# Plain f32 products in place of three half-precision passes in a streaming encoder with product-key experts, on one core

## The chip, the cores and the metric

The kernel runs on 1 core of one Trainium2 chip. The metric is the device time of one execution in microseconds (us), as a median of the runs. Times inside an execution come from one profiled run.

## What is computed

One step of a two-layer encoder over 544 positions: 512 of a prompt and 32 of a sample stream, width 1024, all in f32. Cut to what matters:

```python
for l in range(2):
    sh1, sc1, g1, sh2, sc2, g2 = split(silu(c) @ w_ada[l] + b_ada[l])
    h = rmsnorm(x) * (1 + sc1) + sh1
    if l % 2 == 0:       # h @ w_in -> GLU + depthwise conv w31 + LayerNorm + silu | causal pools; concat @ w_out
        y = mix_even(h)
    else:                # [Bg|Cg|xt] = h @ w_in;  (Bg * conv3(Cg * xt)) @ w_out
        y = mix_odd(h)
    x = x + g1 * y
    h = rmsnorm(x) * (1 + sc2) + sh2
    x = x + g2 * peer(h)
y = rmsnorm(x)

def peer(h):             # 8 heads, top 16 of 128 x 128 experts with one neuron each
    q = h @ wq           # scores of two halves against k1, k2; top 16 of each; top 16 of the sums
    act = gelu(u[eidx] . h)
    return sum(g * act * v[eidx])
```

The expert stage is computed densely: all 16,384 rows of u are multiplied with h, the result passes through gelu, is multiplied by a gate that is zero for experts that were not chosen, and then by v.

## The kernel before

Everything is feature-major: 128 partitions hold features, columns are the 544 positions, mostly taken as two halves of 272 (`COLS`). A weight comes in slots of 128 x 4096 f32 (2 MB).

**Split products.** A product with weights is not done in f32. A slot lands in `raw[lane]`, one of two buffers (ring slots 0 and 1). ACT writes its f16 high part, scaled by 32 or 1, to `parts[lane][:, 0]` (`high`, L1040), DVE the f16 remainder to `parts[lane][:, 1]` (`low`, L1445). The activation is split likewise: for the norms by DVE (L1426, L1428; L1515, L1517) into `HM` and `H16`, the mixers' outputs into `Z16`, the gated activations into `WT` (L1871, L1873). TensorE then makes three passes per product, high x high, high x low and low x high (`PASSES`). The products stand in `chunk_part` (L638, input projections), `project` (L626, output projections), `first_pair` (L729) and `queries` (L756), `u_block` (L790), `v_group` (L834) and `last_v_group` (L853). Readers scale the result back by 1/32.

**The stages of a layer.** Input projections (12 chunks of 128 features in layer 0, 24 in layer 1; in layer 0 interleaved with 24 adaLN slots, which `ada_rows` multiplies in f32 at L688, and with f32 taps of the convolution at L714), output projections, queries and scores (L769, f32), then U and V:

- U: 32 groups of 512 experts. `u_block` makes 128 experts by 544 positions over 8 chunks of features: 16 products, 48 instructions. ACT takes each block through gelu (L1264) into `ahead` in H, and SP stores a group to DRAM. Between the blocks stand the gates: DVE makes one-hot rows (L1822 to L1828), TensorE multiplies them in f16 (L820), ACT copies to a stage (L1286), SP stores to `gates_dram`.
- V: 32 groups. For each of 8 output chunks, `v_group` makes 8 products (24 instructions) from the group's weights and `WT`; DVE adds the result to ACC (L1879). Between its adds DVE prepares the next group: multiplies activations by gates (L1869), splits them, and makes the low part of the next weights. A hardware loop of 15 turns holds two groups.

**What sets the order.** Each engine's program is written out by hand. Counting semaphores join them: `mm_done` counts TensorE's results, `act_read` and `dve_read` their readers, `split[lane]` the finished weight splits. SP loads the next slot into `raw[lane]` when `split[lane]` says that the last was split, so a raw buffer is free again before TensorE has used the weights. PSUM holds four results of two banks.

The norms' column sums (`half_sums`, L668) multiply squares by a matrix of ones in f32, 272 columns each: 8 of them in the norms with odd number, 2 in the others. The product itself:

```python
for k in range(KD):
    for n, (pu, ph) in enumerate(PASSES):
        for half in range(2):
            mm = pe.matmul(ps_halves(u)[:, half, :], parts[lane][:, pu, k * 512 + j * P:k * 512 + (j + 1) * P],
                           H16[:, k, half, ph, :],
                           start=(k == n == 0), stop=(k == KD - 1 and n == 2))
```

Of the kernel before, what the change touches and what calls it, by code (L numbers as in the profile page):

```python
# [26 lines left out]
ALU = mybir.AluOpType  # L27
# [6 lines left out]
P = 128  # L34
D = 1024
# [18 lines left out]
U_SCALE, W_SCALE = 32.0, 16.0  # L54
# [13 lines left out]
BEFORE = ((5, 4), (5 + GROUPS + 6, 4 + GROUPS + 6))  # L68
# [154 lines left out]
def ada_buffer(s):  # L223

    if s < EARLY:
        return FIRST_SLOTS.index(s), None
    i = s - EARLY
    if i in (2, 3):
        return 2 + i, None
    if i < FREE_FROM:  # L230
        return (0, 1, 4, 5)[i % 4], s - 4
    if i < LAST_FREE:
        return (0, 6, 4, 5)[i % 4], s - 4 if i > FREE_FROM else None
    return (4, 0)[i % 2], s - (4, 3, 2, 2, 2, 2)[i - LAST_FREE]
# [7 lines left out]
def _schedule():  # L242
# [5 lines left out]
    for l in range(LAYERS):  # L248
        if l == 0:
            use += FIRST_USES + 2  # L250
            act += POOL_AT - 1
        else:
            use += 4 * IN_SLOTS[l]
            act += KD
# [17 lines left out]
def build(nc, xT, vectors, state_a, state_b, state_c, w_pool, keys, whole_w, split_w, U, V,  # L272
          out_y, out_ap, out_as, out_bp, out_bs, out_cp, out_cs, gates_dram, act_dram, x_dram):
    with ExitStack() as ctx:
# [10 lines left out]
        Z16 = ACCF[:, :].bitcast(F16).rearrange("p (s k t) -> p s k t", s=2, k=KD)  # L285
# [27 lines left out]
        def vecs(name):  # L313
# [18 lines left out]
        ada_at = [part(7008, SLOT), part(12448, SLOT), ring[:, 1, :], ring[:, 3, :],  # L332
                  H[:, :, :].rearrange("p k t -> p (k t)")[:, 0:SLOT], ring[:, 1, :], ring[:, 0, :]]
# [40 lines left out]
        HM = [a.bitcast(F16).rearrange("p (s k t) -> p s k t", s=2, k=KD) for a in (ACCF[:, :], part(8768, KD * T))]  # L374

        H16 = X[:, :, :].rearrange("p k t -> p (k t)").bitcast(F16).rearrange("p (k b s t) -> p k b s t", k=KD, b=2, s=2)
        ahead = H[:, :, :].rearrange("p (a j) t -> p a j t", a=2)
        AB = part(0, 2, 4, T)
        GB = arena[:, 4352:4352 + 2 * T * 8]
        WT = part(13056, 2 * 4 * T).bitcast(F16).rearrange("p (g s j t) -> p g s j t", g=2, s=2, j=4)  # L380

        raw = [ring[:, i, :] for i in range(2)]
        parts = [ring[:, 2 + i, :].bitcast(F16).rearrange("p (s n) -> p s n", s=2) for i in range(2)]
# [8 lines left out]
        ada_in = [sem(f"ada_in{i}") for i in range(7)]  # L392
        early_high, early_split = sem("early_high"), sem("early_split")
        rows_done, rows_read, turn_done, turn_read = (sem(x) for x in "rows_done rows_read turn_done turn_read".split())
        pooled, z_made, z_high = sem("pooled"), sem("z_made"), sem("z_high")
# [7 lines left out]
        raw_in = [sem(f"raw_in{i}") for i in range(2)]  # L403
        high_made = [sem(f"high_made{i}") for i in range(2)]
        split = [sem(f"split{i}") for i in range(2)]
# [3 lines left out]
        hm_high, hm_split = sem("hm_high"), sem("hm_split")  # L409
        h_high, h_split, wf_ready, w_high = sem("h_high"), sem("h_split"), sem("wf_ready"), sem("w_high")  # L410
# [5 lines left out]
        g_in, w_ready, acc_zero = sem("g_in"), sem("w_ready"), sem("acc_zero")  # L416
# [8 lines left out]
        PASSES = ((0, 0), (0, 1), (1, 0))  # L425
# [14 lines left out]
        @block.sync  # L440
        def _(sp):
            def load_ada(s):

                i, before = ada_buffer(s)
                if before is not None:
                    sp.wait_ge(rows_done, before + 1)
                sp.dma_start(ada_at[i], whole_w[s]).then_inc(ada_in[i], 16)

            def load_raw(lane, src, n):

                if n is not None:
                    sp.wait_ge(split[lane], n)
                sp.dma_start(raw[lane], src).then_inc(raw_in[lane], 16)

            def group_of(source, l, group):
                return source[l, group] if isinstance(group, int) else \
                    source[l, bass.ds(group, 1)].rearrange("o p n -> (o p) n")

            sp.dma_start(vec[:, :], vectors).then_inc(vec_in, 16)
            sp.dma_start(X[:, :, :], xT).then_inc(x_in, 16)  # L460
            view = gates_dram.rearrange("p g t e -> g p (t e)")
            for l in range(LAYERS):
                if l == 0:
                    for n, s in enumerate(FIRST_SLOTS):
                        if n == 2:
                            load_raw(0, split_w[0], None)
                        load_ada(s)
                    sp.wait_ge(rows_done, FIRST_SLOTS.index(1) + 1)
                    load_raw(1, split_w[1], None)
                    load_ada(EARLY)  # L470
                    load_ada(EARLY + 1)
                    load_raw(0, split_w[2], 1)
                    sp.wait_ge(hm_split, KD)
                    load_ada(EARLY + 2)
                    sp.wait_ge(split[1], 1)
                    for s in range(EARLY + 3, EARLY + LAST_FREE):
                        if s == EARLY + FREE_FROM:
                            sp.wait_ge(split[0], 2)
                        load_ada(s)
                    sp.wait_ge(rows_done, 15 + 1)  # L480
                    load_raw(1, whole_w[2 * ADA_SLOTS + 1], None)
                    load_ada(EARLY + LAST_FREE)
                    sp.wait_ge(rows_done, 17 + 1)
                    load_raw(0, whole_w[2 * ADA_SLOTS], None)
                    for s in range(EARLY + LAST_FREE + 1, 2 * ADA_SLOTS):
                        load_ada(s)
                    for lane in range(2):
                        load_raw(lane, split_w[3 + lane], 3 - lane)
                    sp.wait_ge(turn_done, TURNS)
                    q_slot = 5  # L490
                else:
                    for i in range(IN_SLOTS[1] + 4):
                        if i < IN_SLOTS[1]:
                            src = split_w[7 + ODD_ORDER[i]]
                        elif i < IN_SLOTS[1] + 2:
                            src = whole_w[2 * ADA_SLOTS + 2 + i - IN_SLOTS[1]]
                        else:
                            src = split_w[7 + i - 2]
                        load_raw(i % 2, src, BEFORE[0][i % 2] + GROUPS + i // 2)
                    q_slot = 7 + IN_SLOTS[1] + 2  # L500
                sp.dma_start(keyT[:, :, :], keys[l]).then_inc(keys_in, 16)
                for h in range(2):
                    sp.wait_ge(dve_read, RESIDUAL[l][h])
                    sp.dma_start(x_dram.rearrange("p (k t) -> p k t", k=KD)[:, :, COLS[h]], X[:, :, COLS[h]]).then_inc(x_stored, 16)
                for lane in range(2):
                    load_raw(lane, split_w[q_slot + lane], BEFORE[l][lane] - 1)
                for lane in range(2):
                    load_raw(lane, U[l, lane], BEFORE[l][lane])

                def u_turn(m):  # L510

                    lane = m % 2
# [1534 lines left out]
```

## Time and profile before

| | us |
|---|---|
| median of 2 runs | 3641.69 (3641.66 to 3641.72) |
| profiled execution, span from first to last instruction | 3636.0 |
| PE busy | 3598.7 |
| PE weight loads (beside PE) | 3018.5 |
| DVE busy | 2610.5 |
| ACT busy | 1019.2 |
| POOL busy | 11.9 |

The profiled execution has no time of its own but its span; the median of the runs is 5.7 us above it. Stages in us from the span's start: layer 0's input projections and adaLN 0 to 181, output projections, norm and queries to 338, U 338 to 1118, V to 1823, layer 1's projections to 2067, queries to 2129, U to 2908, V and the end to 3636.

### The profile page before, as it was taken

The page shows a single profiled execution, that of the slowest core. Times are in us where ns is not written, and L with a number is a line of the kernel's source. Part 1 is how long each engine was busy: PE and PEld are TensorE (multiplying, and loading weights), DVE is VectorE, ACT ScalarE, POOL GpSimd, SP SyncE. Part 2 cuts the span into 40 slices and gives each one's busy share as a digit, 9 for nine tenths or more (in the row PEclk, how much of TensorE's full clock was granted, in tenths as well). Part 3 has the DMA queues.
Part 4 walks back from the last instruction along what each step waited for, and adds up shares of the span by engine and source line. Part 5 has one row for each costly group of instructions (what it writes and reads, how often), then busy time and mean ns, then how long its engine had stood idle before and what let it go on. Part 6 is the DMA issues. An engine that isn't in the chain of part 4 may idle for free.

```text
span 3636.0 us, 73149 instructions
## 1 busy us (share of the span) xinstructions
PE 3598.7 (99%) x31876; PEld 3018.5 (83%) x31876; DVE 2610.5 (72%) x4124; ACT 1019.2 (28%) x948; POOL 11.9 (0%) x34
## 2 busy tenths in 40 slices
PE   8999999999999999999999999999999999999998
PEld 5588888888888888888888888888888888888887
DVE  5979556566656888888865885575566488888887
ACT  4243334334331111111132433333333311111111
POOL 0000000000000000000000000000000000000000
PEclk9999999999999999999999999999999999999999
DMA  9822436455567444555323224454564765445551
GB/s 376 350 107 77 160 146 232 153 189 195 182 224 276 190 190 190 195 200 199 130 93 108 92 109 154 162 200 172 185 220 154 271 244 199 190 190 194 199 201 38
DMA packets 201131, 667.26 MB, mean 184 GB/s; under 512 B 11984, under 2 KB 157536, under 8 KB 157664
## 3 DMA queue, kind: packets, MB, share of 16 engines
q1 hardware_dynamic: 195504, 663.68, 49.1%
q8 instruction: 166, 2.72, 0.3%
q10 hardware_dynamic: 5392, 0.56, 0.1%
q14 instruction: 37, 0.30, 0.0%
q0 software_dynamic: 32, 0.01, 0.0%
HBM read 514.72 MB, written 149.49 MB: 183 GB/s over the span
## 4 chain that ended last, share of the span: by engine, by line
PE 91%; DVE 5%; DMA 3%; ACT 1%; issue 0%; SPq 0%; DVEq 0%; ACTq 0%
PE PS L834 38%; PE PS L790 37%; PE PS L638 5%; PE PS L820 3%; PE PS L756 3%; PE PS L729 1%; PE PS L626 1%; PE PS L688 1%; DMA arena<-gates_dram 1%; DVE ring L1445 1%; PE PS L853 1%; DMA ring<-whole_w 1%; DMA arena<-act_dram 1%; ACT ring L1040 0%; DVE X L1436 0%; PE PS L769 0%
## 5 line engine op out<-in xcount | busy, mean ns | idle before, releaser
L790 PE MATMUL PS<-X,ring 128*128 128x272 f16 x12288 | 1436.9, 279 | 2.4 <-ACT arena L1236 2.4
L834 PE MATMUL PS<-arena,ring 128*128 128x272 f16 x11904 | 1380.7, 279 | 5.8 <-DVE ring L1445 5.8
L790 PEld LDWEIGHTS PS<-X,ring 128*128 128x128 f16 x12288 | 1198.9, 98 | 221.1 <-issue 2.9
L834 PEld LDWEIGHTS PS<-arena,ring 128*128 128x128 f16 x11904 | 1165.3, 98 | 221.2 <-issue 6.4
L1445 DVE SCALAR_TENSOR_TENSOR ring<-ring 128x4096 f16<-128x4096 f32 x148 | 654.7, 4424 | 544.4 <-ACT ring L1040 535.8
L1040 ACT ACTIVATE ring<-ring 128x4096 f16<-128x4096 f32 x148 | 535.1, 3615 | 1179.3 <-PE PS L834 1141.6
L1879 DVE TENSOR_TENSOR ACC<-PS,ACC 128x544 f32<-128x544 f32 x496 | 351.5, 719 | 205.6 <-PE PS L834 205.6
L1264 ACT ACTIVATE H<-PS 128x544 f32<-128x544 f32 x256 | 159.9, 625 | 976.3 <-PE PS L790 976.3
L1869 DVE TENSOR_TENSOR arena<-arena 128x544 f32<-128x544 f32 x256 | 292.4, 1142 | 48.9 <-DMA arena<-act_dram 48.9
L1873 DVE TENSOR_TENSOR arena<-arena 128x544 f16<-128x544 f32 x256 | 185.8, 726 | 8.7
L756 PE MATMUL PS<-X,ring 128*128 128x272 f16 x1152 | 139.0, 281 | 3.9 <-DVE ring L1445 3.9
L1286 ACT COPY ACC<-PS 128x1024 f32<-128x1024 f32 x136 | 131.4, 1016 | 23.4 <-PE PS L820 23.4
L820 PE MATMUL PS<-arena 128*128 128x128 f16 x2176 | 136.4, 218 | 0.0
L756 PEld LDWEIGHTS PS<-X,ring 128*128 128x128 f16 x1152 | 113.3, 99 | 25.3 <-DVE ring L1445 4.3
L820 PEld LDWEIGHTS PS<-arena 128*128 128x128 f16 x2176 | 130.5, 97 | 2.6
L1822 DVE TENSOR_TENSOR arena<-pairs,arena 128x2048 f16<-128x2048 f16 x68 | 83.2, 1223 | 67.4 <-PE PS L820 67.1
L1871 DVE CAST arena<-arena 128x544 f16<-128x544 f32 x256 | 113.7, 444 | 8.8
L638 PE MATMUL PS<-arena,ring 128*128 128x272 f16 x960 | 111.4, 279 | 0.0
L638 PEld LDWEIGHTS PS<-arena,ring 128*128 128x128 f16 x960 | 93.9, 98 | 17.4
L626 PE MATMUL PS<-ACC,ring 128*128 128x272 f16 x768 | 89.8, 279 | 0.7 <-DVE ACC L1658 0.7
L626 PEld LDWEIGHTS PS<-ACC,ring 128*128 128x128 f16 x768 | 75.1, 98 | 15.0 <-DVE ACC L1658 1.0
L1828 DVE TENSOR_TENSOR arena<-arena 128x2048 f16<-128x2048 f16 x68 | 83.0, 1220 | 0.0
(189 smaller groups left out, 1800.5 us busy)
## 6 DMA issues: line engine op xcount, KB each, us to landing
ring<-U SPq DMA_DIRECT2D x64, 2048.0 KB, 10.5
ring<-V SPq DMA_DIRECT2D x64, 2048.0 KB, 7.6
act_dram<-H SPq DMA_DIRECT2D x64, 1088.0 KB, 5.0
gates_dram<-ACC SPq DMA_DIRECT2D x68, 1024.0 KB, 5.3
arena<-gates_dram SPq DMA_DIRECT2D x32, 2176.0 KB, 9.5
arena<-act_dram SPq DMA_DIRECT2D x64, 1088.0 KB, 5.1
ring<-split_w SPq DMA_DIRECT2D x17, 2048.0 KB, 7.6
arena<-whole_w SPq DMA_DIRECT2D x11, 2048.0 KB, 11.9
```

Source lines behind the costliest of these rows:

```text
L626: mm = pe.matmul(ps_halves(u)[:, c, :], parts[i // 2][:, pw, at:at + P], Z16[:, ph, k, COLS[h]], start=(start and n == 0 and k == ks[0]), ...
L638: mm = pe.matmul(ps_halves(u)[:, half, :], parts[lane][:, pw, k * 512 + m * P:k * 512 + (m + 1) * P], HM[l][:, ph, k, COLS[half]], start=( ...
L756: mm = pe.matmul(ps_halves(u)[:, half, :], parts[lane][:, pw, k * 512 + c % 4 * P:k * 512 + (c % 4 + 1) * P], H16[:, k, half, ph, :], star ...
L790: mm = pe.matmul(ps_halves(u)[:, half, :], parts[lane][:, pu, k * 512 + j * P:k * 512 + (j + 1) * P], H16[:, k, half, ph, :], start=(k == ...
L820: mm = pe.matmul(ps(u, 1024)[:, i * P:(i + 1) * P], E2[:, buf, b, :, e], G1[:, buf, n, b, :, e], start=(n == 0), stop=(n == 1))
L834: mm = pe.matmul(ps_halves(u)[:, half, :], parts[lane][:, pv, j * D + c * P:j * D + (c + 1) * P], WT[:, grp, pw, j, half * HALF:(half + 1) ...
L1040: act.activation(parts[lane][:, 0, :], raw[lane], ACT.Copy, scale=scale).then_inc(high_made[lane], 1)
L1264: act.activation(dst.rearrange("p (b c) -> p b c", b=2), ps_halves(u), ACT.Gelu_apprx_tanh, scale=1.0 / U_SCALE).then_inc(act_read, 1)
L1445: dve.scalar_tensor_tensor(out=parts[lane][:, 1, :], in0=raw[lane], scalar=scale, in1=parts[lane][:, 0, :], op0=ALU.mult, op1=ALU.subtract ...
L1869: dve.tensor_tensor(a, a, gate, ALU.mult).then_inc(wf_ready, 1)
L1873: dve.tensor_tensor(WT[:, grp, 1, j, :], a, WT[:, grp, 0, j, :], ALU.subtract).then_inc(w_ready, 1)
L1879: dve.tensor_tensor(acc, ps_halves(u), acc, ALU.add).then_inc(dve_read, 1)
```

## The change

All weight products become single f32 products: `matmul` with the f32 slot as stationary and the f32 activation as moving operand. `PASSES`, `high`, `low`, the splits of activations, the scaling by 32 and their semaphores go. The ring becomes four whole slots in turn: slot n of the kernel's weights lands in `ring[:, n % 4]`, and SP loads it when TensorE is through with slot n - 4 (`used_up`, a value of `mm_done`). The modulated norm is written by ACT to its place (ACC, arena or H) without DVE, `ahead` moves from H to X, and ACT waits for the stores of X before the first gelu. The V loop holds four groups in 7 turns. SP's program stands behind TensorE's in the file, and in the U stage a group's gate stores are issued before its weight transfer.

```diff
-U_SCALE, W_SCALE = 32.0, 16.0
+W_SCALE = 16.0
...
-        ada_at = [part(7008, SLOT), part(12448, SLOT), ring[:, 1, :], ring[:, 3, :],
-                  H[:, :, :].rearrange("p k t -> p (k t)")[:, 0:SLOT], ring[:, 1, :], ring[:, 0, :]]
+        ada_at = [part(7008, SLOT), part(12448, SLOT), ring[:, 2, :], ring[:, 3, :],
+                  H[:, :, :].rearrange("p k t -> p (k t)")[:, 0:SLOT], ring[:, 0, :]]
...
-            def u_block(lane, j):
+            def u_block(n, j):
 
                 u = begin("act")
                 for k in range(KD):
-                    for n, (pu, ph) in enumerate(PASSES):
-                        for half in range(2):
-                            mm = pe.matmul(ps_halves(u)[:, half, :], parts[lane][:, pu, k * 512 + j * P:k * 512 + (j + 1) * P],
-                                           H16[:, k, half, ph, :],
-                                           start=(k == n == 0), stop=(k == KD - 1 and n == 2))
+                    for half in range(2):
+                        mm = pe.matmul(ps_halves(u)[:, half, :], ring[:, n % RING, k * 512 + j * P:k * 512 + (j + 1) * P],
+                                       H[:, k, COLS[half]], start=(k == 0), stop=(k == KD - 1))
                 mm.then_inc(mm_done, 1)
+                spent(n)
...
-                        for n, (pv, pw) in enumerate(PASSES):
-                            for half in range(2):
-                                mm = pe.matmul(ps_halves(u)[:, half, :], parts[lane][:, pv, j * D + c * P:j * D + (c + 1) * P],
-                                               WT[:, grp, pw, j, half * HALF:(half + 1) * HALF],
-                                               start=(j == n == 0), stop=(j == 3 and n == 2))
+                        for half in range(2):
+                            mm = pe.matmul(ps_halves(u)[:, half, :], ring[:, n % RING, j * D + c * P:j * D + (c + 1) * P],
+                                           WT[:, q % 2, j, COLS[half]], start=(j == 0), stop=(j == 3))
...
+            def load(n, src):
+
+                if n >= RING:
+                    sp.wait_ge(mm_done, used_up[n - RING])
+                sp.dma_start(ring[:, n % RING, :], src).then_inc(ring_in[n % RING], 16)
...
                 for tile in ROUTE:
                     for i in range(SPAN[tile]):
                         for j in range(4):
                             for s in gate_steps(tile, i, j):
                                 if s % 2:
                                     spill(tile, s // 2)
+                        u_turn(m)
                         store_act(m)
                         m += 1
...
-            def high(lane, scale):
-
-                lanes[lane].n += 1
-                act.wait_ge(raw_in[lane], lanes[lane].at() * 16)
-                act.wait_ge(mm_done, w.use.at())
-                act.activation(parts[lane][:, 0, :], raw[lane], ACT.Copy, scale=scale).then_inc(high_made[lane], 1)
...
+                act.wait_ge(x_stored, 32 * (l + 1))
...
-            def low(lane, scale):
-
-                lanes[lane].n += 1
-                dve.wait_ge(high_made[lane], lanes[lane].at())
-                dve.scalar_tensor_tensor(out=parts[lane][:, 1, :], in0=raw[lane], scalar=scale, in1=parts[lane][:, 0, :],
-                                         op0=ALU.mult, op1=ALU.subtract).then_inc(split[lane], 1)
...
-                def weigh(a, gate, grp, j):
-
-                    wf.n += 1
-                    dve.tensor_tensor(a, a, gate, ALU.mult).then_inc(wf_ready, 1)
-                    dve.wait_ge(wf_ready, wf.at())
-                    dve.tensor_copy(WT[:, grp, 0, j, :], a).then_inc(w_high, 1)
-                    dve.wait_ge(w_high, wf.at())
-                    dve.tensor_tensor(WT[:, grp, 1, j, :], a, WT[:, grp, 0, j, :], ALU.subtract).then_inc(w_ready, 1)
+                def weigh(slot, lane, j):
+
+                    gate = GB[:, slot * T * 8:(slot + 1) * T * 8].rearrange("p (t e) -> p t e", e=8)[:, :, 4 * lane + j]
+                    dve.tensor_tensor(WT[:, lane, j, :], AB[:, lane, j, :], gate, ALU.mult).then_inc(w_ready, 1)
```

On TensorE, in the first U stage around the first prompt tile's turn and gates (L810 and L811 are the turn of the picks, L820 the gates), before:

```order
L790 MATMUL PS<-X,ring 128x272 x816
L810 MATMUL PS<-ident,stat 128x128 x2
L811 MATMUL PS<-ident,stat 128x128
L790 MATMUL PS<-X,ring 128x272 x192
L820 MATMUL PS<-arena 128x128 x32
L790 MATMUL PS<-X,ring 128x272 x48
```

and now (L635 is `u_block`, L655 and L656 the turn, L665 the gates):

```order
L635 MATMUL PS<-H,ring 128x272 x272
L655 MATMUL PS<-ident,stat 128x128 x2
L656 MATMUL PS<-ident,stat 128x128
L635 MATMUL PS<-H,ring 128x272 x64
L665 MATMUL PS<-arena 128x128 x32
L635 MATMUL PS<-H,ring 128x272 x16
```

Each product of a block stands once where it stood three times, and nothing else moves. The counts are of products in the program.

On DVE, between the last gates' one-hot rows and the V loop, the first group's activations are gated; before (behind the first multiplication's split):

```order
L1869 TENSOR_TENSOR arena<-arena 128x544
L1871 CAST arena<-arena 128x544
L1873 TENSOR_TENSOR arena<-arena 128x544
L1869 TENSOR_TENSOR arena<-arena 128x544
L1871 CAST arena<-arena 128x544
L1873 TENSOR_TENSOR arena<-arena 128x544
L1869 TENSOR_TENSOR arena<-arena 128x544
L1871 CAST arena<-arena 128x544
L1873 TENSOR_TENSOR arena<-arena 128x544
L1445 SCALAR_TENSOR_TENSOR ring<-ring 128x4096
```

and now (L1686 to L1692 make the one-hot rows, L1724 is `weigh`):

```order
L1686 TENSOR_TENSOR arena<-pairs,arena 128x2048
L1689 TENSOR_TENSOR arena<-pairs,arena 128x2048
L1691 TENSOR_TENSOR arena<-arena 128x2048
L1692 TENSOR_TENSOR arena<-arena 128x2048
L1724 TENSOR_TENSOR arena<-arena 128x544 x4
```

Four multiplications are left; the eight splitting operations and the low part of the weights are gone from this place.

## Rows read from the trace of the kernel before

**Rows 1.** The page's head: span, and TensorE's busy time.
```profile
span 3636.0 us, 73149 instructions
PE 3598.7 (99%) x31876; PEld 3018.5 (83%) x31876; DVE 2610.5 (72%) x4124; ACT 1019.2 (28%) x948; POOL 11.9 (0%) x34
```

**Rows 2.** TensorE's groups by form: count, busy us, mean ns, idle before them.
```profile
L790 PE MATMUL PS<-X,ring 128*128 128x272 f16 x12288 | 1436.9, 279 | 2.4 <-ACT arena L1236 2.4
L834 PE MATMUL PS<-arena,ring 128*128 128x272 f16 x11904 | 1380.7, 279 | 5.8 <-DVE ring L1445 5.8
...
L729 PE MATMUL PS<-arena,ring 128*128 128x272 f16 x192 | 22.7, 279 | 1.0 <-DVE arena L1428 1.0
...
L790 PEld LDWEIGHTS PS<-X,ring 128*128 128x128 f16 x12288 | 1198.9, 98 | 221.1 <-issue 2.9
...
L769 PEld LDWEIGHTS PS<-keyT,arena 128*128 128x128 f32 x256 | 30.7, 192 | 0.5
```

**Rows 3.** The chain that ended last: start us, us, what.
```profile
431.81 94.52 PE PS L790 x816
...
1076.55 15.41 DMA arena<-gates_dram
1092.37 11.59 DMA arena<-act_dram
1117.83 691.12 PE PS L834 x5952
```

**Rows 4.** Three stretches: length, then busy us by engine; clock, DMA share, GB/s.
```profile
0.00:91.00 91.00, 80.27 (x593) 52.18 (x594) 53.26 (x75) 37.37 (x62) 3.34 (x30) 0.94 0.91 376
91.00:181.00 90.00, 87.42 (x603) 49.67 (x602) 84.05 (x115) 22.85 (x40) 0.00 (x0) 1.00 0.88 353
...
1118.00:1823.00 705.00, 705.00 (x6074) 595.03 (x6073) 588.00 (x671) 117.80 (x38) 1.07 (x2) 1.00 0.50 191
```

**Rows 5.** TensorE's timeline at the ends of both V stages: start us, us.
```profile
1822.69 3.83 PE L668 MATMUL PS<-H,ones 128*128 128x272 f32 x16
1826.35 8.50 PE L853 MATMUL PS<-arena,ring 128*128 128x272 f16 x72
...
3611.05 3.83 PE L668 MATMUL PS<-H,ones 128*128 128x272 f32 x16
3614.72 8.50 PE L853 MATMUL PS<-arena,ring 128*128 128x272 f16 x72
```

**Rows 6.** TensorE's timeline in the first query stage.
```profile
251.19 1.95 PE L769 MATMUL PS<-keyT,arena 128*128 128x128 f32 x16
252.98 5.72 PE L756 MATMUL PS<-X,ring 128*128 128x272 f16 x48
...
280.91 7.40 PE L756 MATMUL PS<-X,ring 128*128 128x272 f16 x48 [1.96 <-DVE ring L1445]
```

**Rows 7.** Groups of DVE and ACT by form.
```profile
L1445 DVE SCALAR_TENSOR_TENSOR ring<-ring 128x4096 f16<-128x4096 f32 x148 | 654.7, 4424 | 544.4 <-ACT ring L1040 535.8
L1879 DVE TENSOR_TENSOR ACC<-PS,ACC 128x544 f32<-128x544 f32 x496 | 351.5, 719 | 205.6 <-PE PS L834 205.6
L1869 DVE TENSOR_TENSOR arena<-arena 128x544 f32<-128x544 f32 x256 | 292.4, 1142 | 48.9 <-DMA arena<-act_dram 48.9
...
L1040 ACT ACTIVATE ring<-ring 128x4096 f16<-128x4096 f32 x148 | 535.1, 3615 | 1179.3 <-PE PS L834 1141.6
```

**Rows 8.** The waits of TensorE: us in total, times, longest.
```profile
PE PS L834 <- DVE ring L1445: 5.8, 2, 3.3
PE PS L688 <- DMA ring<-whole_w: 4.0, 1, 4.0
PE PS L756 <- DVE ring L1445: 3.9, 2, 2.0
...
PE PS L638 <- DVE ACC L1517: 1.2, 4, 0.6
```

**Rows 9.** The page's list of DMA issues: KB each, us to landing.
```profile
ring<-U SPq DMA_DIRECT2D x64, 2048.0 KB, 10.5
```

More of the change, by code:

```diff
@@ L624, in project, with chunk_part @@
                         at = k * 512 + (2 * i + c) % 4 * P
-                        for n, (pw, ph) in enumerate(PASSES):
-                            mm = pe.matmul(ps_halves(u)[:, c, :], parts[i // 2][:, pw, at:at + P], Z16[:, ph, k, COLS[h]],
-                                           start=(start and n == 0 and k == ks[0]), stop=(stop and n == 2 and k == ks[-1]))
+                        mm = pe.matmul(ps_halves(u)[:, c, :], ring[:, (n + i // 2) % RING, at:at + P], ACC[:, k, COLS[h]],
+                                       start=(start and k == ks[0]), stop=(stop and k == ks[-1]))
                 return mm
-            def chunk_part(u, l, lane, c, ks, ready=None):
+            def chunk_part(u, l, n, c, ks, ready=None):
                 m = c % 4
@@ L635, in chunk_part, with project_chunk @@
                         ready(k)
[L636 to L639 removed]
+                    for half in range(2):
+                        mm = pe.matmul(ps_halves(u)[:, half, :], ring[:, n % RING, k * 512 + m * P:k * 512 + (m + 1) * P],
+                                       IN[l][:, k, COLS[half]], start=(k == 0), stop=(k == KD - 1))
                 return mm
[L642 removed]
+            def project_chunk(l, n, c):
                 u = begin("act" if l == 0 or KD <= c < 2 * KD else "dve")
[L645 to L649 removed]
+                chunk_part(u, l, n, c, range(KD)).then_inc(mm_done, 1)
+                spent(n)
             def column_sums(u, src, ks, chunks, semaphore, value, gap=0):
@@ L716, in conv_taps, with first_pair @@
                 return mm
-            def first_pair(norm, i, h, of, sums=None):
+            def first_pair(norm, n, i, h, src, sums=None):
                 u = begin("act")
@@ L851, in pair @@
                             at = j * D + (2 * i + c) * P
-                            for n, (pv, pw) in enumerate(PASSES):
-                                mm = pe.matmul(ps_halves(u)[:, c, :], parts[1][:, pv, at:at + P], WT[:, 1, pw, j, COLS[h]],
-                                               start=(j == n == 0), stop=(j == 3 and n == 2))
+                            mm = pe.matmul(ps_halves(u)[:, c, :], ring[:, last % RING, at:at + P], WT[:, 1, j, COLS[h]],
+                                           start=(j == 0), stop=(j == 3))
                     mm.then_inc(mm_done, 1)
@@ L1202, in _ @@
                     store_state(out_cs, EC[:, :, EC_W - EC_PAD:EC_W])
-                    for c in range(KD):
-                        w.take("dve")
-                        act.wait_ge(dve_read, w.dve.at())
-                        act.copy(Z16[:, 0, c, :], BG[:, c, :]).then_inc(z_high, 1)
-                        if c % 4 == 3:
-                            high(c // 4, 1.0)
+                    w.take("dve", KD)
                 first = w.dve.n + 1
@@ L1307, in _ @@
                         gelu(ahead[:, m % 2, j, :])
-                    high(m % 2, 1.0)
-                w.take("dve", KD)
-                with loop(act, BODIES - 1, *w.steps(dve=16), (lanes[0], 1), (lanes[1], 1)):
-                    for lane in range(2):
-                        high(lane, 1.0)
-                        w.take("dve", KD)
+                w.take("dve", KD * (GROUPS - 1))
                 last = l + 1 == LAYERS
-                if not last:
-                    high(0, U_SCALE)
                 load_root()
@@ L1940, in _ @@
                 last_pair(1, 0)
-                if not last:
-                    low(0, U_SCALE)
                 last_pair(2, 0)
```

631 lines of the change are left out of this document (257 added, 374 removed).

## The prediction

> **What bounds the kernel now.** I read the head of the page first: the span is 3636.0 us and the multiplying side of TensorE (PE) is busy in 3598.7 us of it [rows 1]. So little but PE can set the time, and the first question is what PE is busy with. The matmul groups kept apart by shape answer it: nine groups are half-precision products with a 128x128 stationary and 272 columns, from 12,288 instructions down to 192 (the two largest and the smallest stand in [rows 2]). Their counts add up to 28,608 instructions and their busy times to 3340.7 us. Each instruction is one of three passes of a product, so there are 28,608 / 3 = 9,536 products (the code gives the same: 4,096 each in the two U stages and V stages together, 1,344 in projections and queries). Everything else on PE (gates, scores, adaLN rows, sums, taps) is in neither part of the change and keeps its form.
>
> The mean of one in a group, 279 ns, is the time from start to end of a pipelined instruction, not what it costs in a row of them. For that I take long stretches of the chain of waits: 816 in 94.52 us is 115.8 ns each, 5,952 in 691.12 us is 116.1 ns [rows 3]. I take 115.9 ns. 272 columns at 2.4 GHz are 113.3 ns, so the array runs at its streaming rate at the upper clock, with 2.6 ns on top. Neither the splitting on DVE and ACT nor the transfers hold it up: in the first V stage (1118 to 1823) PE is busy in all 705.00 us, at a granted clock of 1.00, beside 588.00 us of DVE [rows 4].
>
> **The price of an f32 product.** No f32 product with a weight from the ring and 272 columns stands in the trace, but its twin does: the norm's column sums at L668, 128x128 stationary, 272 columns, f32. The timeline has them back to back among half-precision ones: 16 instructions from 1822.69 until the next group begins at 1826.35, 3.66 us or 228.75 ns each [rows 5]; the same place in the second layer has 3.67 us for 16, 229.4 ns [rows 5]. I take 229.0. And there are two PE instructions for each product: a half_sums call of the odd norms is 8 matmuls in the code and 16 rows here. 229.0 is 2 x 113.3 + 2.4, so each instruction streams its columns twice: four passes where the split had three. A product costs 458.0 ns in place of 3 x 115.9 = 347.7.
>
> The twin has one weakness: its stationary is always the matrix of ones. The scores at L769 load a new f32 stationary for each product: 16 instructions from 251.19 until 252.98, 112 ns each at 128 columns (106.7 ns for two streams) [rows 6]. Loading a fresh f32 stationary thus fits within 112 ns, and 229 ns leave it covered. Bounds for an instruction: 228.75 from below and 229.4 + 0.6 (what the longer stretch of V costs over U, doubled) = 230.0 from above. On 19,072 instructions that is 4363 to 4387 us.
>
> Before: 28,608 x 115.9 = 3315.7 us. After: 19,072 x 229.0 = 4367.5 us. Difference +1051.8 us, and nearly all of it lies on the path, since PE is what the end is made of.
>
> **What the change removes beside it.** On DVE the low parts of the weights, 654.7 us at 4424 ns each, and on ACT the high parts, 535.1 us [rows 7], and on DVE the two operations that split the gated activations after their multiplication, which stays at 1.142 us [rows 7]. All this runs beside PE, and PE waited for it only as the list of waits says: 5.8 us for the weights at the two starts of V, 3.9 us for the weights of a query slot, 1.2 us for the first split activations [rows 8]: 10.9 us, which go. After one of these waits the clock fell: the 48 instructions at 280.91 took 7.40 us against 5.72 for the same 48 before it [rows 6], +1.7 us at the 1.2 GHz level after 1.96 us without work. That goes too. Together -12.6 us. What is late next at the V starts are the gates and activations, not the split: the last two U groups now last 2 x 64 x 0.458 = 58.6 us on PE, and the transfers before the first V product (15.41 and 11.59 us in the chain [rows 3]) and four multiplications of 1.142 us make 31.6 us. Covered.
>
> **What it moves and adds.** The weights' transfers are the same bytes, 2 MB each; a U one lands in 10.5 us [rows 9], and a group now takes PE 64 x 0.458 = 29.3 us. SP issues group m+4 when PE is through with group m, three groups or 88 us ahead: no wait. In the U stage SP now issues the gates' stores before the next weight transfer, and behind that weight transfer, which waits for PE, is queued the store of the activations; ACT needs that room two groups later, 29 us or more. The new wait on ACT for both stores of X stands before the first gelu, after the whole query phase of some 100 us. In V, activations are asked for two groups ahead of use, 29 us at least, and gates likewise. DVE's work per V group falls from 588.00 / 31 = 19.0 us [rows 4] to 8 x 0.719 + 4 x 1.142 = 10.3 us [rows 7], beside 29.3 us of PE. Each of these costs nothing under PE; uncovered, the dearest would be a whole weight transfer, 10.5 us, at a stage's start, four such starts: +42 us at most. From below they can bring no more than what is left of PE's idle time after the 10.9, 3636.0 - 3598.7 - 10.9 = 26.4 us.
>
> The place to doubt is layer 0's first 181 us. There the DMA moves 376 and 353 GB/s at 0.91 and 0.88 of its time, and DVE is busy in 84.05 of the second 90 us [rows 4]. PE's 192 products there grow by 192 x 0.1103 = 21.2 us, the bytes stay, and DVE gets lighter, so I let the growth count in full and the waits at nothing.
>
> **The sum.** 3636.0 + 1051.8 - 12.6 = 4675.2 us of span. The median of the runs is 3641.7, 5.7 us above the profiled span (start and end around it), so the median after is 4675.2 + 5.7 = 4680.9 us, about 4681, or 28.5% more.
>
> A rule of the Trainium skill speaks for a worse end. Its page "TensorE: Matmul & The Clock Gate", section "Part 3: Packing small matmuls — row/col tiling", says that a weight load overlaps with running matmuls only when it goes to another row group, and its section on fast weight load leaves f32 out of the fast path, which by its load formula is an estimate of 107 ns per load. Here every load fills all rows, and the rows at 115.8 and 112 ns show it hidden all the same; by the rule alone, and the page's figure, the sum would be some 2040 us higher.
>
> **Rivals.**
> Exposed loads. The f32 load of weights, listed at 192 ns in the trace against 98 for half precision [rows 2], cannot be hidden when stationaries come from the ring in a steady stream. Bounded by L769, where load and streaming together take 112 ns [rows 6], it would add at most 19,072 x 0.112 = 2136 us: 6816 us. Against it are the same rows and the 16 loads of L668. The Trainium skill's rule above is this rival.
> Transfers in layer 0. The landing places of the adaLN slots go from seven entries to six, and the ring's slot 1 is no longer among them, so that PE may wait there. If the stage stays at the DMA's rate with one exposed transfer of 9 to 12 us for each of three rotations: +27 to +36 us, and work at the fallen clock after it as much as another 20: 4708 to 4737 us. For it speak the two DMA shares, and 4.0 us of wait for whole_w [rows 8]; against it that PE asks for two slots every 11 us now instead of every 9.3.
> Faster, by instructions. If a product's time were set by what an instruction costs to load and start and not by its columns, 19,072 f32 instructions at the 112 ns of L769 would replace 28,608 at 115.9: 2136 against 3316 us, -1180, so about 2450 us. It decides wherever columns don't bind; the load of f16 at 98 ns against a rhythm of 115.8 makes it look possible. Against it stands L668, where 272 columns in f32 take 229 ns, twice what 128 take.
> A change that doesn't do what it says would leave three passes: no, the order of instructions has one product where three stood.
>
> **Chances.** Forecast as worked out (4650 to 4705): 0.84. Layer 0 or a stage's start waits: 0.12. Exposed loads, whole or in part: 0.03. Faster: 0.01. The range takes the forecast's bounds of the product (-5 and +19), of the waits (-26 and +42), and the transfer rival: 4645 to 4735. A change under 2% could hardly be told from none by this measurement; faster by more than that 0.01, within 0.01, slower 0.98.
>
> **What would show it.** The changed profile should have 19,072 f32 instructions of 272 columns in place of rows 2, 229 ns apart, still two per product; PE busy for 99% of a span near 4675; DVE down by some 920 us (654.7 and twice 31 x (19.0 - 10.3 - 4.4)) and ACT by 535; no wait for the ring in U and V; each U stage longer by 2048 x 0.1103 = 226 us, each V stage likewise. A rhythm above 235 ns would prove the price wrong, waits over 60 us in total the covers.

## The result and the profile after

The changed kernel takes 4682.84 us (two runs, 4682.68 and 4682.99) against 3641.69 us before: a ratio of 1.286, 95% interval 1.282 to 1.290, slower. The prediction said 4681, within 4645 to 4735. The profiled span is 4681.2 us.

The head of the page of the changed kernel answers to [rows 1]:

```profile
span 4681.2 us, 51979 instructions
PE 4657.0 (99%) x22340; PEld 3841.6 (82%) x22340; DVE 1644.7 (35%) x3334; ACT 483.1 (10%) x786; POOL 11.9 (0%) x34
```

PE executes 9,536 instructions fewer and is busy 1058.3 us longer. DVE loses 965.8 us of work and ACT 536.1 us, and but for the waits below none of that shows in the time.

TensorE's groups by form, answering to [rows 2] (U is now L635, V is L679, the queries are L601):

```profile
L635 PE MATMUL PS<-H,ring 128*128 128x272 f32 x8192 | 1895.3, 393 | 0.0
L679 PE MATMUL PS<-arena,ring 128*128 128x272 f32 x7936 | 1819.2, 392 | 2.2 <-ACT X L1210 2.2
L601 PE MATMUL PS<-H,ring 128*128 128x272 f32 x768 | 180.0, 392 | 0.0
```

Two f32 instructions stand where three half-precision ones stood: 8,192 for 12,288. The mean of one (393 ns) again tells only start to end. The rhythm is read from the chain that ended last, answering to [rows 3]:

```profile
520.19 124.72 PE PS L635 x544
...
1404.41 909.59 PE PS L679 x3968
```

124.72 us for 544 instructions is 229.3 ns each, 909.59 for 3,968 is 229.2 (predicted: 229.0). The waits of the changed TensorE that the profile puts down to a releaser, answering to [rows 8], are all in this list (15.3 of 24.2 us without work):

```profile
PE PS L501 <- ACT H L1077: 4.0, 1, 4.0
PE PS L534 <- DMA ring<-whole_w: 3.7, 1, 3.7
PE PS L501 <- ACT arena L994: 2.3, 1, 2.3
PE PS L679 <- ACT X L1210: 2.2, 2, 1.1
PE PS L544 <- ACT keyT L1040: 1.5, 2, 0.8
PE PS L718 <- POOL ones L1286: 1.0, 1, 1.0
PE PS L534 <- DMA arena<-whole_w: 0.6, 1, 0.6
```

Three things are to be seen. No wait is for the ring in U and V. The waits for DVE at the V starts, in the queries and in the projections are gone. And a smaller one has come out from behind: before the V loop PE waits for the readers of its last results (a drain), 1.1 us at each of two starts (L679 for ACT's last gelu), which the longer wait for the split had covered.

Three stretches, answering to [rows 4] (the third is the first V stage, now longer):

```profile
0.00:91.00 91.00, 81.64 (x410) 55.59 (x411) 32.36 (x57) 23.79 (x48) 3.35 (x30) 0.94 0.82 335
91.00:181.00 90.00, 89.91 (x506) 55.05 (x505) 67.50 (x94) 12.80 (x39) 0.00 (x0) 1.00 0.88 349
...
1404.00:2314.00 910.00, 909.59 (x3969) 754.18 (x3970) 310.20 (x371) 1.45 (x2) 0.00 (x0) 1.00 0.37 146
```

In the second stretch, the one that was to be doubted, PE is busy 89.91 of 90 us while the DMA works at 0.88 of its time. In V PE is busy all the time, beside 310.20 us of DVE work in 910 us. The first U stage with the wait behind it takes 1006.4 us (398.06 to 1404.41) in place of 779.5, 226.9 more where 226 was said.

The first theory was thus: a product costs its streams of columns, four for f32 and three for the split, and the splitting, the weight loads and the transfers are hidden in both kernels. The rivals to be told apart from it on the chip: that the cost is peculiar to f32 (an exposed weight load, or 4-byte operands); that the splitting had a price of its own; that the four-slot ring is what holds the new kernel together.

### The profile page after: what moved, and what is told of

Read it like the earlier page. It is cut to its first block, busy times and chain, and to the rows that moved or that the text cites. A ratio compares the mean times of both kernels' runs of the same rounds, so it can differ in the third digit from the quotient of the medians.

```text
span 4681.2 us, 51979 instructions
## 1 busy us (share of the span) xinstructions
PE 4657.0 (99%) x22340; PEld 3841.6 (82%) x22340; DVE 1644.7 (35%) x3334; ACT 483.1 (10%) x786; POOL 11.9 (0%) x34
## 4 chain that ended last, share of the span: by engine, by line
PE 99%; DMA 1%; DVE 0%; ACT 0%; SPq 0%; issue 0%; DVEq 0%
PE PS L635 40%; PE PS L679 39%; PE PS L486 5%; PE PS L601 4%; PE PS L665 3%; PE PS L475 3%; PE PS L574 2%; PE PS L698 1%; PE PS L534 1%; PE PS L615 1%; DMA ring<-whole_w 1%; DMA arena<-whole_w 0%; PE PS L513 0%; PE PS L560 0%; PE PS L501 0%; DVE H L1763 0%
## 5 line engine op out<-in xcount | busy, mean ns | idle before, releaser
L635 PE MATMUL PS<-H,ring 128*128 128x272 f32 x8192 | 1895.3, 393 | 0.0
L679 PE MATMUL PS<-arena,ring 128*128 128x272 f32 x7936 | 1819.2, 392 | 2.2 <-ACT X L1210 2.2
L635 PEld LDWEIGHTS PS<-H,ring 128*128 128x128 f32 x8192 | 1549.7, 190 | 314.7 <-issue 0.4
L679 PEld LDWEIGHTS PS<-arena,ring 128*128 128x128 f32 x7936 | 1507.7, 190 | 313.7 <-issue 3.1
L1210 ACT ACTIVATE X<-PS 128x544 f32<-128x544 f32 x256 | 159.7, 624 | 1643.7 <-PE PS L635 1643.7
L1724 DVE TENSOR_TENSOR arena<-arena 128x544 f32<-128x544 f32 x256 | 291.1, 1139 | 86.5 <-DMA arena<-act_dram 86.5
L1004 ACT ACTIVATE H<-X 128x544 f32<-128x544 f32 x32 | 20.9, 654 | 2050.0 <-DVE X L1368 2050.0
L1686 DVE TENSOR_TENSOR arena<-pairs,arena 128x2048 f16<-128x2048 f16 x68 | 83.2, 1224 | 349.2 <-PE PS L665 348.8
L601 PE MATMUL PS<-H,ring 128*128 128x272 f32 x768 | 180.0, 392 | 0.0
L601 PEld LDWEIGHTS PS<-H,ring 128*128 128x128 f32 x768 | 144.1, 190 | 28.2
L486 PE MATMUL PS<-arena,ring 128*128 128x272 f32 x640 | 146.8, 392 | 0.0
L486 PEld LDWEIGHTS PS<-arena,ring 128*128 128x128 f32 x640 | 121.6, 190 | 25.1
L665 PEld LDWEIGHTS PS<-arena 128*128 128x128 f16 x2176 | 130.5, 97 | 12.3
L665 PE MATMUL PS<-arena 128*128 128x128 f16 x2176 | 136.4, 218 | 0.0
L475 PE MATMUL PS<-ACC,ring 128*128 128x272 f32 x512 | 118.1, 393 | 0.0
L475 PEld LDWEIGHTS PS<-ACC,ring 128*128 128x128 f32 x512 | 97.2, 190 | 20.0
L486 PEld LDWEIGHTS PS<-ACC,ring 128*128 128x128 f32 x384 | 72.7, 192 | 22.9 <-issue 8.4
L486 PE MATMUL PS<-ACC,ring 128*128 128x272 f32 x384 | 91.5, 398 | 0.0
## 6 DMA issues: line engine op xcount, KB each, us to landing
ring<-U SPq DMA_DIRECT2D x64, 2048.0 KB, 10.3
```

Source lines behind the costliest of these rows:

```text
L475: mm = pe.matmul(ps_halves(u)[:, c, :], ring[:, (n + i // 2) % RING, at:at + P], ACC[:, k, COLS[h]], start=(start and k == ks[0]), stop=(s ...
L486: mm = pe.matmul(ps_halves(u)[:, half, :], ring[:, n % RING, k * 512 + m * P:k * 512 + (m + 1) * P], IN[l][:, k, COLS[half]], start=(k == ...
L601: mm = pe.matmul(ps_halves(u)[:, half, :], ring[:, n % RING, k * 512 + c % 4 * P:k * 512 + (c % 4 + 1) * P], H[:, k, COLS[half]], start=(k ...
L635: mm = pe.matmul(ps_halves(u)[:, half, :], ring[:, n % RING, k * 512 + j * P:k * 512 + (j + 1) * P], H[:, k, COLS[half]], start=(k == 0), ...
L665: mm = pe.matmul(ps(u, 1024)[:, i * P:(i + 1) * P], E2[:, buf, b, :, e], G1[:, buf, n, b, :, e], start=(n == 0), stop=(n == 1))
L679: mm = pe.matmul(ps_halves(u)[:, half, :], ring[:, n % RING, j * D + c * P:j * D + (c + 1) * P], WT[:, q % 2, j, COLS[half]], start=(j == ...
```

## The experiments

### A fourth half-precision pass

```diff
-        PASSES = ((0, 0), (0, 1), (1, 0))
+        PASSES = ((0, 0), (0, 1), (1, 0), (1, 1))
```

(and the last pass, not the third, closes a group)

> The kernel before with a fourth half-precision pass (low x low) in every product; nothing left out. Theory (a product costs its streams of 272 columns, the rest is hidden): 9,536 more instructions at 115.9 ns, +1105 us, 4747 us in all; each instruction keeps 115.9 ns. It should lie above the changed kernel (4682.8) by 9,536 x (463.6 - 458.4) = 50 us for the cheaper start of the f32 instruction and 13 us of waits. Rival (the change's cost is something peculiar to f32: its weight load at 190 ns, or the reading of 4-byte operands): four half-precision passes then need clearly less than one f32 product, under 4600 us.

Measured: 4725.88 us. It is 43.0 us above the changed kernel, where 50 and 13 were expected: the 13 us of waits are gone here too. The chain shows the rhythm unmoved:

```profile
522.22 126.03 PE PS L790 x1088
...
1413.57 919.42 PE PS L834 x7936
```

126.03 us for 1,088 is 115.84 ns. Four half-precision passes are 463.4 ns, an f32 product is 458.5 ns. The estimate was 21 us too high, in three parts by the profiles. PE's time without work fell by 10.0 us (37.3 to 27.3): the waits for the split go here as well, and the V starts are left with the same 1.1 us each. PE's busy time grew by 1098.1 us and not 1105. And the profiled execution before was some 4 us shorter than the median that the estimate started from. The rival that f32 has a peculiar cost falls. What the change cost is a fourth stream. f32 does it slightly cheaper, which fits two instructions with 2.4 to 2.6 ns beside their streams in place of four with 2.5.

### Narrow columns: the f32 weight load by itself

```diff
-                u = begin("act")
+                u, wide = begin("act"), 136 if n < V_AT[0] else 68
                 for k in range(KD):
                     for half in range(2):
-                        mm = pe.matmul(ps_halves(u)[:, half, :], ring[:, n % RING, k * 512 + j * P:k * 512 + (j + 1) * P],
-                                       H[:, k, COLS[half]], start=(k == 0), stop=(k == KD - 1))
+                        for a in range(0, HALF, wide):
+                            mm = pe.matmul(ps_halves(u)[:, half, a:a + wide], ring[:, n % RING, k * 512 + j * P:k * 512 + (j + 1) * P],
+                                           H[:, k, half * HALF + a:half * HALF + a + wide], start=(k == a == 0),
+                                           stop=(k == KD - 1 and a + wide == HALF))
```

> The changed kernel with U's products cut in narrower pieces, each with its own weight load: 4 x 136 columns in layer 0, 8 x 68 in layer 1. It measures the f32 weight load by itself. Theory (the load of some 112 ns per instruction runs beside the streaming and counts only where it is longer): layer 0's 8,192 instructions of 136 columns at 2 x 56.7 + 2.4 = 116 ns, stage +10 us; layer 1's 16,384 of 68 columns at 112 ns of load against 59 of streaming, +896 us; 5590 us in all. Rival (a part of the load stands exposed behind every instruction): layer 0's stage grows by 8,192/2 x (exposed part), +200 us for 50 ns, and layer 1's by thrice that besides.

Measured: 5581.1 us, 9 us from the estimate. TensorE's timeline has a long run of each width, 136 columns in layer 0 and 68 in layer 1:

```profile
520.49 126.24 PE L636 MATMUL PS<-H,ring 128*128 128x136 f32 x1088
...
2729.12 128.85 PE L636 MATMUL PS<-H,ring 128*128 128x68 f32 x1152
```

Together with the chain's 126.08 us for the first and 128.78 for the second (the timeline's length has the last instruction's own latency in it), an instruction of 136 columns takes 115.9 ns and one of 68 columns 111.8 ns. At 68 columns the two streams are only 56.7 ns, so something else sets 111.8 ns. It is not a price of every instruction: in the same trace 16 half-precision instructions of 128 columns, each with a load of its own, take 0.92 us, 57.5 ns each.

```profile
519.57 1.08 PE L667 MATMUL PS<-arena 128*128 128x128 f16 x16
520.49 126.24 PE L636 MATMUL PS<-H,ring 128*128 128x136 f32 x1088
```

What is left is something of the f32 instruction itself, and I take it to be its weight load, listed at 191 ns from start to end against 98 for half precision. At 136 columns 113.3 ns of streams cover it, and at 272, with 226.7 ns of them, it is covered twice over. The rival of the exposed load falls: a load that runs only after the streams would have made 136 columns cost 225 ns (113.3 and 111.8).

One limit of this run: the pieces of one product load the same slice of the ring again and again, 24,576 loads for 24,576 instructions of L636, so it prices the loads but not a change of the stationary at each one. For stationaries that change with every product the changed kernel itself is the witness, with its 229.2 ns.

The rule of the Trainium skill ("TensorE: Matmul & The Clock Gate", "Part 3: Packing small matmuls — row/col tiling") that a load overlaps only with matmuls of other row groups does not describe these runs, in which every load fills all rows and is hidden all the same. The load formula of the same page ("LDWEIGHTS (loading the stationary operand)") gives an estimate of 107 ns for 128 columns; the 111.8 ns measured here agree with that to 5%.

### Less splitting, all passes

```diff
-                        low(m % 2, U_SCALE)
+                        low(m % 2, U_SCALE, 256)
```

(`low` takes a number of columns; the same at the two places in V.)

> The kernel before with the low part of the weights of U and V made for 256 of 4096 columns only (the rest of the low parts is stale; all three passes are still made). It takes some 125 x 4.1 = 515 us of work off DVE. Theory (this work lies beside PE, which waits for it only at the two starts of V): -6 to -9 us, 3633 to 3636 us, PE's rhythm 115.9 ns as before. Rival (the splitting slows PE by contention for the memory, and its removal is worth more than its waits): -30 us or more.

Measured: 3633.95 us (3631.45 to 3634.75) against 3640.72 beside it, a ratio of 0.998, interval 0.997 to 0.999: some 7 us. Its page's head:

```profile
span 3631.9 us, 73149 instructions
PE 3596.1 (99%) x31876; PEld 3017.4 (83%) x31876; DVE 2129.8 (59%) x4124; ACT 1019.5 (28%) x948; POOL 11.9 (0%) x34
```

DVE has shed 481 us and PE 2.6. The waits at the V starts went from 5.8 to 2.2 us: the drain of 1.1 us at each start shows here as well. Of PE's 2.6 us, 1.5 stand in the first V loop, which takes 689.61 us here and 691.12 before [rows 3]. The kernel before has the shorter time too, in layer 1:

```profile
2907.70 689.61 PE PS L834 x5952
```

So its first V loop had no slower rhythm (both come to 115.9 ns but for those 1.5 us). PE had waited 3.33 us for the split there, and the clock was down for the start of the loop, as the kernel's windows show (0.63 granted):

```profile
1117.80:1122.00 4.20, 4.17 (x23) 2.99 (x24) 0.00 (x0) 2.01 (x1) 0.00 (x0) 0.63 0.62 193
```

In layer 1, behind a wait of 2.50 us, it did not fall (1.00 from 2907.7 on). Shorter waits and less busy time make 6.2 of the 7 us. The rival that the splitting slowed PE by 30 us or more falls: under three passes, the work that this run takes off DVE is worth its two waits and the clock behind one of them.

### Two passes, and two passes with less splitting

```diff
-        PASSES = ((0, 0), (0, 1), (1, 0))
+        PASSES = ((0, 0), (0, 1))
```

(and the second pass closes a group; the splitting is all still done)

> The kernel before without its third pass (low weights x high activations are left out of every product; the splitting is still done). Theory (PE's streams set the time, DVE is next): each U stage -2048 x 115.9 = -237 us, the projections and queries -156 us, but in V a group needs 19.0 us of DVE against 14.8 of PE, so V falls only from 705 to about 600 us each: 2805 us in all. Rival (the splitting never counts, PE alone sets the time even then): 3642 - 1105 = 2537 us.

Measured: 2973.26 us, 168 us more than my estimate and 436 us more than PE alone. PE alone no longer sets the time; DVE does, and in more places than the V stages that I had named. The largest waits of TensorE:

```profile
PE PS L834 <- DVE arena L1873: 170.9, 92, 2.3
PE PS L834 <- DVE ring L1445: 36.6, 2, 18.4
PE PS L790 <- DVE ring L1445: 29.8, 12, 9.6
PE PS L756 <- DVE ring L1445: 26.4, 6, 8.9
PE PS L810 <- DVE stat L1806: 15.3, 4, 3.8
PE PS L729 <- DVE ring L1445: 11.3, 2, 5.7
```

V with its last group took 595 us (910.5 to 1505.9) where I had 600, with DVE busy 553.29 of 565 us in its middle. What I had left out is the rest, read from the starts of the stages in both traces. The projections, norms and queries before the two U stages gave 34 us together and not 156 (the first U starts at 323.7 in place of 338.3). The U stages gave 193 and 218 us and not 237 each; in that is that PE stood 18.2 and 18.4 us at the V starts for a chain of multiplications, splits and low part that U's shorter last groups no longer cover. In such gaps the granted clock falls too: the mean is 0.954 here, 0.997 before.

> two_passes (third pass left out) with the low part of the weights of U and V made for 256 of 4096 columns only. two_passes took 2973 us, PE waiting 273 us or more for DVE. Theory (the splitting is a price as soon as PE has two passes): it falls by most of those waits, to 2650 us, against 2537 us for PE's streams alone. Rival (the waits come from the chain of high part, low part and products per buffer, of which ACT's 3.6 us stay, or from the transfers): above 2850 us.

Measured: 2751.50 us, 222 us less, and between theory and rival. The same shortening of DVE's low part that was worth 7 us under three passes is worth 222 under two. The 2650 were not reached, since the split of the activations stays (57.8 us of waiting for L1873), as do the low parts in the queries (26.9 us) and the V start's chain (28.4 us). Of the 222 us, 151 are time without work on PE and 71 are PE's busy time (2614.5 to 2543.3) on the same instructions, with the mean granted clock up from 0.954 to 0.975: so read, a third of the gain is clock that the gaps had cost.

### How far ahead the weights must be

In U, two groups or one group ahead in place of four:

```diff
-                for m in range(RING):
+                for m in range(2):
                     load(U_AT[l] + m, U[l, m])
...
-                    load(U_AT[l] + m + RING, expert_weights(l, m + RING))
+                    sp.wait_ge(mm_done, used_up[U_AT[l] + m])
+                    load(U_AT[l] + m + 2, expert_weights(l, m + 2))
...
```

(with 1 in place of 2 for one group ahead; the rest of V's first groups are loaded behind the last group of U)

> The changed kernel with U's weight transfers issued two groups ahead in place of four (the transfer for group m+2 waits until PE is through with group m). Theory (29 us of cover against some 10 us of transfer): 4683 us, within 5. Rival (the ring's depth is what keeps the new kernel from waiting): +100 us or more.

Measured: 4682.70 us, no difference from 4682.84. Four slots are more than f32 needs in U: a transfer issued two groups ahead has one group's 29 us of products to hide behind, and it lands in 10.2 us.

> The changed kernel with U's weight transfers issued one group ahead: PE starts group m+1 only when a transfer that was issued at the end of group m has landed. Theory: some 30 groups of each U stage expose 10.3 us, and PE's clock falls in such a gap, 2 to 3 us more: 60 x 12.5 = +750 us, 5430 us. Rival (the landing is shorter when nothing else is on the way): 60 x 6 = +360 us.

Measured: 5544.52 us, 114 us above my estimate. The list of waits and a piece of the timeline:

```profile
PE PS L635 <- DMA ring<-U: 690.1, 62, 14.0
PE PS L679 <- DMA ring<-V: 21.1, 2, 10.5
```
```profile
612.97 31.11 PE L635 MATMUL PS<-H,ring 128*128 128x272 f32 x128 [10.11 <-DMA ring<-U]
654.15 31.00 PE L635 MATMUL PS<-H,ring 128*128 128x272 f32 x128 [10.07 <-DMA ring<-U]
```

64 waits sum to 711 us, 11.1 each, where I had put 60 of 10.3. The 128 instructions behind a wait take 31.1 us in these rows and 31.0 to 32.7 elsewhere; without one, 29.3. PE's busy time in U grew from 1895.3 to 2042.1 us, 2.3 us per gap, while the granted clock's mean fell to 0.928. Part of each restart runs at the 1.2 GHz level: in the first 4.85 us behind the gap at 654.15 the mean granted is 0.70, then 1.00. 711 + 147 = 858 of the 862 us measured. So the rival, shorter landings, falls, and this is what the ring's cover is worth in U.

### Fewer streams: one pass in U and V

The experiments say that in this kernel the number of streams is what counts until something else binds. So the opposite direction was tried, on the kernel before:

```diff
-                    for n, (pu, ph) in enumerate(PASSES):
+                    for n, (pu, ph) in enumerate(PASSES[0:1]):
...
-                    wf.n += 1
-                    dve.tensor_tensor(a, a, gate, ALU.mult).then_inc(wf_ready, 1)
-                    dve.wait_ge(wf_ready, wf.at())
-                    dve.tensor_copy(WT[:, grp, 0, j, :], a).then_inc(w_high, 1)
-                    dve.wait_ge(w_high, wf.at())
-                    dve.tensor_tensor(WT[:, grp, 1, j, :], a, WT[:, grp, 0, j, :], ALU.subtract).then_inc(w_ready, 1)
+                    dve.tensor_tensor(WT[:, grp, 0, j, :], a, gate, ALU.mult).then_inc(w_ready, 1)
```

(and DVE's low part of the weights is made for 256 of 4096 columns, as above)

> The kernel before with one half-precision pass in U and V (both low parts are left out of these products and mostly not made; projections, queries and scores keep three passes). PE's need falls by 16,384 x 115.9 = 1899 us to 1743 us. Theory (PE is no longer the bound; per group the transfers of 4.3 MB at some 380 GB/s take 11.3 us, DVE 10.6 in V and 327 us per U stage, and the two raw buffers make a chain of load, high part and products): 2250 us, between 2000 and 2450. Rival (PE stays the bound): 1750 us.

Measured: 2318.43 us. The bound has left PE, as expected; it waited 128.0 us in U and 43.7 us in V for what is left of the weights' low part, which stands behind DVE's other work (and 107.6 us in V for the gated activations, L1868). The next run takes the low part away:

```diff
-                        high(m % 2, U_SCALE)
+                        high(m % 2, U_SCALE, split)
...
-                        low(m % 2, U_SCALE, 256)
```

> one_pass_uv (2318 us), without DVE's remaining low part in U and V: ACT, which makes the high part, gives the slot free and ready by itself. The low parts are left out of U's and V's products. PE waited there 172 us for the low part behind DVE's other work. Theory: most of that goes, 2180 us; the transfers, some 667 MB at 420 GB/s, allow no less than 1590 us. Rival (the wait for DVE is taken over by one for the transfers or for ACT): above 2280 us.

Measured: 2254.73 us (2252.65 to 2258.71), a ratio of 0.620 to the kernel before, interval 0.618 to 0.621. 64 us were won where some 140 were expected. Two parts of its page and the waits of ACT show why:

```profile
PE   7999997778777568888789999788778775688886
...
DMA  9992225899999999999922332289999999999993
GB/s 388 379 386 95 96 102 194 330 305 335 327 314 335 315 397 428 427 427 427 375 75 80 109 134 76 109 303 322 329 312 336 323 309 349 428 427 427 426 429 137
```
```profile
ACT ring L1040 <- DMA ring<-V: 362.6, 43, 21.6
ACT ring L1040 <- DMA ring<-U: 126.6, 26, 9.5
```

In both V stages the transfers run at 427 GB/s in slice after slice with 9 tenths or more busy, and ACT, which makes the high parts, waits 362.6 us for V's weights. No slice of any run here is above 429 GB/s, so I read V as bound by what it loads; no run with fewer bytes tested that. In U, at 305 to 335 GB/s, PE waits for ACT and DVE and ACT for transfers, and which of them binds stays open. The rival was right about V. This version is faster than both kernels; its U and V products carry half-precision operands, so it trades precision that the other two keep.

## Why the prediction was right

**The price of a product** was the whole matter, and it held. 229.0 ns for an f32 instruction, read from the column sums and from their 16 rows for 8 matmuls, came out at 229.2 to 229.3 (four half-precision passes measured 463.4 ns per product against 458.5, so it is the fourth stream that was paid); on 19,072 instructions the difference is 4 to 5 us, inside the bounds that were given.

**The weakness of the twin** (its stationary never changes) was met with the scores' 112 ns. The changed kernel itself, with weights from the ring, kept 229.2 ns, and the narrow products put the load at 111.8 ns.

**The counts** held: 19,072 f32 instructions.

**A misreading in the bounds.** The 116.1 ns of the first V loop were taken for a rhythm, and the upper bound of 230.0 ns was made from them. They were 115.9 ns and 1.5 us of fallen clock behind the wait of 3.33 us, as layer 1's loop shows. The bound came out too wide, which did no harm. The range's upper end is also not what its terms give: 4681 + 19 + 42 is 4742, and the transfer rival reached 4737, while 4735 was written.

**Work beside PE at nothing**: held, by the smaller low parts (7 us for 481 us of DVE) and by the profile after. DVE lost 965.8 us where some 920 were said; most of the miss is the splitting of the gated activations, 299.5 us in the trace before (113.7 at L1871, 185.8 at L1873) and put at 267. It lay beside PE and cost nothing. The waits for the split went as worked out; a drain of 1.1 us at each V start took the place of two of them. PE's idle time in the span fell by 13.1 us (37.3 to 24.2) where 10.9 was said.

**Layer 0** did not turn to the transfers: 4.3 us of waits for whole_w against 4.0. The rival at 4708 to 4737 did not come about.

**The offset was wrong, and hid an error: that the median came within 2 us is in part luck.** The prediction added 5.7 us, the median's distance from the profiled span. Runs whose span and time are both known have 1.7 to 1.9 us between them (4682.99 and 4681.2 for the changed kernel; 3640.46 and 3638.7 for the one before). The profiled execution before was simply one of the shorter: in the 20 runs of the kernel before that stand beside the experiments it took 3635.91 to 3642.20. So the forecast of the span, 4675.2, was 6.0 us too low, and the offset 4 us too high; the median fell between them. The 6.0 us are 8.2 of busy time, less 2.2 of idle time. Of the 8.2, the f32 rhythm makes 4.4 and the old one 1.7 (115.84 and not 115.9); the fallen clock at the first V start, which goes and was not taken off, works 1.5 the other way. Some 3.6 us stay untraced.

**The rivals** all lost. For a case in which columns no longer count, the narrow products show where it would begin: near 131 columns in f32, an estimate from the 111.8 ns of the load and 2.4 ns beside two streams.

## What to carry to other kernels

Count streams, not instructions: where PE is busy throughout and its loads are covered (here at 136 columns and more), a product costs (columns / clock) times passes, and a way of writing it that needs one pass more costs that pass in full, however much work it takes off the other engines. Look for a twin of the new operation in the old trace and read its rhythm from a run of neighbours, never from the mean of one; where the twin differs in one respect, bound that respect with another row. Work hidden under the bounding engine is worth its waits only, and the clock behind them: 7 us here under three passes; under two passes the same work was worth 222 us. Take the distance between span and time from one and the same run, never a median less another run's span. A long stretch that comes out slower per instruction may be a fallen clock at its start: compare it with the same stretch of another layer before calling it a rhythm.

## What the runs showed of the hardware

- An f32 matmul with 128x128 stationary is two instructions in the trace, each of two streams: 229.2 ns at 272 columns, 115.9 at 136. At 68 columns the load of an f32 stationary sets 111.8 ns, while a half-precision instruction of 128 columns with its own load takes 57.5 ns.
- Four half-precision passes cost 463.4 ns, one f32 product 458.5 ns: on a busy PE, splitting saved time with three passes and not with four.
- A gap of 10 to 14 us on PE cost 2.3 us more behind it on the mean, work of 29.3 us then taking 31.0 to 32.7 us. The clock also fell behind waits of 1.96 and 3.33 us in the kernel before (0.58 and 0.63 granted over the next 4 us), and not behind one of 2.50 us.
- The transfers of one core reached 429 GB/s, as a mean over a fortieth of the span, and no more in any run here.
- The same kernel varied by 6 us between runs (3635.91 to 3642.20).
